# Reordering the prefix, the first body tile and the weight fold of a hybrid recurrent decoder block on eight cores

**Profiler page.** How to read it: one execution, slowest core, us unless ns; L and a number is a source line. 1 busy time by engine, 2 the same in 40 slices (tenths; PEclk the granted TensorE clock), 3 DMA queues, 4 the chain that set the end, 5 groups by cost and what they waited for, 6 DMA issues and landing times.

```text
span 1112.2 us, 17407 instructions; the slowest of 8 cores (1106.8 to 1112.2 us)
## 1 busy us (share of the span) xinstructions
PE 970.5 (87%) x4783; PEld 462.0 (42%) x4872; DVE 442.2 (40%) x716; ACT 387.8 (35%) x743; POOL 421.0 (38%) x433
## 2 busy tenths in 40 slices
PE   1868989649879988669999999999999999999996
PEld 0324644324344443334444444444444444444443
DVE  2378423813835727552534433311111111111345
ACT  2366534425435334353655422211111111111343
POOL 3755046246365464501222455433322333333210
PEclk9989999879989998778999999999999999999998
DMA  9999430290130022200500473001800400000224
GB/s 169 293 200 201 73 60 1 86 205 23 48 105 1 1 77 76 39 1 23 130 2 1 76 126 65 1 1 23 130 1 1 77 1 1 1 1 2 76 77 152
DMA packets 16598, 72.94 MB, mean 66 GB/s; under 512 B 2560, under 2 KB 4736, under 8 KB 12032
## 3 DMA queue, kind: packets, MB, share of 16 engines
q0 software_dynamic: 4896, 32.70, 18.3%
q1 hardware_dynamic: 11616, 39.13, 10.7%
HBM read 89.85 MB, written 14.68 MB: 94 GB/s over the span
## 4 chain that ended last, share of the span: by engine, by line
PE 70%; DVE 10%; issue 7%; DMA 5%; ACT 4%; POOL 2%; DVEq 0%; another core or an unknown queue 0%; ACTq 0%; SPq 0%; POOLq 0%
PE psum L349 28%; PE psum L705 19%; PE psum L639 4%; PE psum L657 3%; PE psum L344 3%; PE psum L564 3%; DVE sb_scr L1146 3%; DMA sb_wreg<-w_out 2%; PE psum L363 2%; DMA sb_xt<-xp 2%; DVE sb_scr L1305 2%; PE psum L486 1%; PE psum L438 1%; PE psum L760 1%; DVE sb_scr L1180 1%
## 5 line engine op out<-in xcount | busy, mean ns | idle before, releaser
L349 PE MATMUL psum<-sb_scr,sb_wreg 128*128 128x512 bf16 x1287 | 304.2, 387 | 20.1 <-DVE sb_scr L1146 10.5
L1294 DVE TENSOR_TENSOR sb_xt<-sb_xt,psum 128x512 f32<-128x512 f32 x184 | 124.2, 685 | 338.2 <-PE psum L705 284.3
L1563 POOL TENSOR_TENSOR sb_scr<-sb_xt 128x512 bf16<-128x512 f32 (+1 forms) x132 | 141.8, 1091 | 220.3 <-PE psum L344 151.3
L1731 POOL TENSOR_TENSOR sb_scr<-sb_scr 128x512 bf16<-128x512 f32 x128 | 132.5, 1042 | 243.1 <-ACT sb_scr L1100 243.1
L349 PEld LDWEIGHTS psum<-sb_scr,sb_wreg 128*128 128x128 bf16 x1312 | 128.9, 99 | 179.2 <-issue 34.4
L1100 ACT ACTIVATE sb_scr<-psum 128x512 f32<-128x512 f32 x128 | 76.4, 597 | 348.3 <-PE psum L349 328.6
L705 PE MATMUL psum<-sb_scr,sb_wreg 128*128 128x512 bf16 x723 | 161.9, 379 | 0.9
L1146 DVE SCALAR_TENSOR_TENSOR sb_scr<-sb_xt,sb_gains,psum 128x512 bf16<-128x512 f32 x128 | 86.8, 741 | 71.2 <-ACT psum L799 71.2
L705 PEld LDWEIGHTS psum<-sb_scr,sb_wreg 128*128 128x128 bf16 x736 | 71.9, 98 | 87.3 <-issue 1.6
L344 PE MATMUL psum<-sb_scr,sb_ones 128*128 128x512 bf16 (+1 forms) x152 | 55.6, 399 | 40.9 <-POOL sb_scr L1563 29.7
L639 PE MATMUL psum<-sb_wreg,sb_scr 128*128 128x512 bf16 x251 | 60.5, 393 | 1.1 <-issue 0.9
(11 more groups left out here) (144 smaller groups left out, 1047.7 us busy)
## 6 DMA issues: line engine op xcount, KB each, us to landing
sb_wreg<-w_ff POOLq DMA_DIRECT2D x12, 1024.0 KB, 13.4
sb_xt<-xp SPq DMA_DIRECT2D x16, 512.0 KB, 14.4
sb_xt<-x SPq DMA_DIRECT2D x16, 512.0 KB, 13.9
y<-sb_xt SPq DMA_DIRECT2D x16, 512.0 KB, 3.3
sb_wreg<-w_in POOLq DMA_DIRECT2D x5, 1024.0 KB, 18.9
sb_scr<-w_ff POOLq DMA_DIRECT2D x4, 1024.0 KB, 16.2
sb_wreg<-w_xk POOLq DMA_DIRECT2D x2, 1024.0 KB, 16.1
sb_scr<-w_xv POOLq DMA_DIRECT2D x2, 1024.0 KB, 18.9
```

Of the source, the lines that this page charges most:

```text
L349: ins = pe.matmul(bank[b], w[:, kc, c0:c0 + 128], src[:, kc, :], start=(kc == 0), stop=(kc == 7))
L1294: v.tensor_tensor(x[:, dc, :], x[:, dc, :], bank[b], ALU.add).then_inc(s_res, 1)
L1563: p.tensor_tensor(sq_at(n, kc)[:, 0:w], src[:, kc, :], src[:, kc, :], ALU.mult).then_inc(s_sq, 1)
L1731: p.tensor_tensor(uT[c % 2][:, fc, :], r, r, ALU.mult).then_inc(s_u, 1)
```

**Timings so far.**

| | us |
|---|---|
| median of 3 runs | 1115.49 |
| lowest, highest | 1112.37, 1116.08 |
| the profiled execution's own time | 1113.76 |
| its span on the slowest core (core 2) | 1112.2 |
| spans of the eight cores | 1106.8 to 1112.2 |
| busy: PE, DVE, ACT, POOL | 970.5 (87%), 442.2 (40%), 387.8 (35%), 421.0 (38%) |
| PE on the chain that ended last | 70% |

**Reference program.**

```python
D_MODEL, BATCH, SEQ, CHUNK, MEM_LEN, D_FF = 1024, 4, 4096, 64, 256, 4096   # 4 heads of 128 keys, 128 values
POOL_WINDOWS = (2, 4, 8, 16)

def reference(x, mem, ...):
    h = rmsnorm(x, norm_mix_g)
    q_pre, f_pre, i_pre, g_pre, p = split(einsum('bsd,de->bse', h, w_in))      # five blocks of 512 columns
    f = lb + (1.0 - lb) * sigmoid(f_pre)
    # S_t = diag(f_t) S_{t-1} + (1 - f_t) v_t^T,  o_t = S_t^T q_t   (v = i_pre), chunkwise
    o = hgrn2_chunkwise(silu(q_pre), 1.0 - f, i_pre, log(f))
    o = o * rsqrt(mean(o * o) + EPS) * hgrn_norm_g
    o_a = o * silu(g_pre)
    o_b = multiscale_pool(p, w_pool, pool_scale)      # trailing means minus the token, 128x128 map per group
    x = x + concat(o_a, o_b) @ w_out
    hq, hm = rmsnorm(x, norm_x_g), rmsnorm(mem, norm_mem_g)
    scores = (hq w_xq)(hm w_xk)^T / 16
    x = x + softmax(scores) (hm w_xv) w_xo
    x = x + square(relu(rmsnorm(x, norm_ffn_g) @ w_ff1)) @ w_ff2
    return rmsnorm(x, final_norm_g)
```

**Change tried.**

- The norm's sums get two PSUM banks in the prefix (6 and 7 in turn), so the ring of the other prefix products has six banks instead of seven.
- Prefix tile 0 to 2: the f products of heads 0 and 1 are accumulated chunk by chunk as hT arrives (`f_chunks`); the sums of P1 stand behind all products of tile 0, those of P2 between v products of tile 1. ACT and DVE copy v and do norms in a new order; f and v weights are loaded in halves, V ahead of the second x tile, and the first tile's squares are shared by ACT and DVE.
- Body tile 0: f, v, q, g in this order; its scans, exponents and ke are computed beside the q and g products, with a second buffer for log f (`Lb0`).
- `fold_attention` does VO first and A second, and all 16 pairs go through the two staging tiles in eight spills; the squares of the next tile start ahead of the pooling windows.
- w_out is loaded in body tile 1 instead of body tile 0, and `fold` stands before the second `chain` of body 1 instead of behind the first.

```diff
+        stage = [xview(4 + 4 * i, 4096, BF16, "p (d c) -> p d c", d=2) for i in range(2)]
+        Lb0 = view(44, 4096, F32, "p (h t) -> p h t", h=2)
...
         def nb(n):
 
-            return 6 if n == "Z1" else 7
+            return 6 if n in ("P1", "P3", "m0", "Z1") else 7
 
         def nb_before(n):
 
-            return {"Z1": None, "Z2": "Z0"}.get(n, NORMS[NI[n] - 1] if NI[n] else None)
+            two = {"P0": None, "P1": None, "P2": "P0", "P3": "P1", "M": "P2", "m0": "P3", "m1": "M", "Z1": None, "Z2": "Z0"}
+            return two[n] if n in two else NORMS[NI[n] - 1]
...
-            ring = {"G": [0, 1, 2], "P": [0, 1, 2, 3, 4, 5, 6], "OB": [3, 4], "ST": [5, 6], "OS": [5, 6, 3, 4],
+            ring = {"G": [0, 1, 2], "P": [0, 1, 2, 3, 4, 5], "OB": [3, 4], "ST": [5, 6], "OS": [5, 6, 3, 4],
...
-                elif n == "P0" and kc % 2:
-                    pe.wait_ge(s_sq0, kc // 2 + 1)
+                elif n == "P0":
+                    pe.wait_ge(s_sq0d if kc % 2 else s_sq0a, kc // 2 + 1)
...
+            def f_chunks(T):
+
+                w = in_w(IN_F)
+                bb = [take(("f", T, h), "P", (s_th, 4 * T + h + 1)) for h in range(2)]
+                for kc in range(8):
+                    need_hT(f"P{T}", kc)
+                    for h in range(2):
+                        ins = pe.matmul(bank[bb[h]], w[:, kc, 128 * h:128 * h + 128], hT[T % 2][:, kc, :], start=(kc == 0),
+                                        stop=(kc == 7))
+                        if kc == 7:
+                            ins.then_inc(full[bb[h]], 1)
+                f_proj(T, 2, "P")
+                f_proj(T, 3, "P")
+
             pe.wait_ge(s_set, 1)
             for kc in range(8):
                 sums("P0", kc)
-            for i in range(3):
-                pe.wait_ge(cb_in[i], 16)
             for T in range(4):
-                need_hT(f"P{T}")
-                for h in range(4):
-                    f_proj(T, h, "P")
-                    if T < 2:
-                        sums(f"P{T + 1}", 2 * h)
-                        sums(f"P{T + 1}", 2 * h + 1)
+                if T < 3:
+                    f_chunks(T)
+                    if T == 2:
+                        for kc in range(4):
+                            sums("P3", kc)
+                else:
+                    need_hT("P3")
+                    for h in range(4):
+                        f_proj(3, h, "P")
+                        sums("M", 2 * h)
+                        sums("M", 2 * h + 1)
+                if T == 1:
+                    for i in range(3):
+                        pe.wait_ge(cb_in[i], 16)
                 if T:
                     kd_T(T - 1, 0, "P")
                 for n in range(4):
                     v_proj(T, n, "P")
-                    if T in (1, 2):
-                        sums(("P3", "M")[T - 1], 2 * n)
-                        sums(("P3", "M")[T - 1], 2 * n + 1)
                     if T and n == 1:
                         kd_T(T - 1, 1, "P")
                         prefix_states(T - 1, 0)
+                    if T == 1 and n in (0, 1):
+                        for kc in range(4 * n, 4 * n + 4):
+                            sums("P2", kc)
+                    if T == 2 and n < 2:
+                        sums("P3", 4 + 2 * n)
+                        sums("P3", 5 + 2 * n)
                     if T and n == 2:
                         prefix_states(T - 1, 1)
+                if T == 0:
+                    for kc in range(8):
+                        sums("P1", kc)
...
             def fold_attention():
                 pe.wait_ge(s_kva, 4)
                 pe.wait_ge(s_kvd, 4)
+                for half in range(2):
+                    pe.wait_ge(kv_in["xo"][half], 16)
+                for i in range(8):
+                    h, mc = divmod(i, 2)
+                    for half in range(2):
+                        b = take(("VO", i, half), "P", ((s_kvd if half else s_kva), 4 + i + 1))
+                        for e in range(2):
+                            ins = pe.matmul(bank[b], vT[:, 2 * h + e, 128 * mc:128 * mc + 128], xo_w[half][:, 2 * h + e, :],
+                                            start=(e == 0), stop=(e == 1))
+                        ins.then_inc(full[b], 1)
                 for dc in range(8):
                     if dc % 4 == 0:
...
-                        b = take(("A", dc, hp), "P", ((s_kvd if hp else s_kva), 4 + dc + 1))
+                        b = take(("A", dc, hp), "P", ((s_kvd if hp else s_kva), 12 + dc + 1))
...
-                        ins.then_inc(full[b], 1)
-                for half in range(2):
-                    pe.wait_ge(kv_in["xo"][half], 16)
-                    for i in range(8):
-                        h, mc = divmod(i, 2)
-                        b = take(("VO", half, i), "P", ((s_kvd if i % 2 else s_kva), 12 + 4 * half + i // 2 + 1))
-                        for e in range(2):
-                            ins = pe.matmul(bank[b], vT[:, 2 * h + e, 128 * mc:128 * mc + 128], xo_w[half][:, 2 * h + e, :],
-                                            start=(e == 0), stop=(e == 1))
                         ins.then_inc(full[b], 1)
...
+                if i == 0:
+                    for h in range(4):
+                        f_proj(4, h, "P")
+                    for n in range(4):
+                        v_proj(4, n, "P")
+                    for h in range(4):
+                        head("q", h)
+                        sums("m1", 2 * h)
+                        sums("m1", 2 * h + 1)
+                    for h in range(4):
+                        head("g", h)
+                    p_proj(1)
+                    fold_attention()
+                    return
...
-                if back:
-                    chain(m, 0)
-                if i == 1:
-                    fold()
...
-                    chain(m, 1)
-                    o_sums(m, 0)
+                if i == 1:
+                    fold()
+                chain(m, 1)
+                o_sums(m, 0)
...
-                    fold_attention()
-                if back:
-                    for dc in range(8):
-                        out_proj(m, dc, "OUT")
+                for dc in range(8):
+                    out_proj(m, dc, "OUT")
...
-                        if 4 * (T - 4) + h >= 2:
+                        if T > 4:
                             a.wait_ge(s_qe, 4 * (T - 4) + h - 1)
-                    a.activation(out=Lb[:, h % 2, :], in_=th[:, h, :], func=AF.Ln, scale=lsc[h], bias=lbi[h]).then_inc(s_ln, 1)
+                    a.activation(out=lb_of(T - 4, p)[:, h % 2, :], in_=th[:, h, :], func=AF.Ln, scale=lsc[h],
+                                 bias=lbi[h]).then_inc(s_ln, 1)
...
+            def exps_prefix(T, p):
+                a.wait_ge(s_ext, 2 * T + p + 1)
+                for h in (2 * p, 2 * p + 1):
+                    ins = a.activation(out=Dp[h], in_=Dp[h], func=AF.Exp, scale=-1.0, bias=pv[:, h:h + 1])
+                ins.then_inc(s_ed, 1)
+                if T:
+                    a.wait_ge(s_stp, 4 * (T - 1) + 2 * p + 2)
+                a.activation(out=pv[:, 4 + 2 * p:6 + 2 * p], in_=pv[:, 2 * p:2 * p + 2], func=AF.Exp).then_inc(s_exs, 1)
+
             for T in range(4):
                 for h in range(4):
                     tanh_f(T, h)
-                if T < 2:
+                a.wait_ge(s_sm, 4)
+                ln_f(T, 0)
+                if T == 0:
+                    copy_v(0, 0)
+                else:
+                    kdT_copy(T - 1, 0)
+                if T in (1, 2):
                     rs(f"P{T + 1}")
-                ln_f(T, 0)
+                ln_f(T, 1)
+                if T == 0:
+                    copy_v(0, 2)
+                    rs("P1")
+                else:
+                    kdT_copy(T - 1, 1)
                 if T:
-                    kdT_copy(T - 1, 0)
-                ln_f(T, 1)
-                if T:
-                    kdT_copy(T - 1, 1)
-                for p in range(2):
-                    a.wait_ge(s_ext, 2 * T + p + 1)
-                    for h in (2 * p, 2 * p + 1):
...
-                copy_v(T, 0)
-                copy_v(T, 2)
-                if T in (1, 2):
-                    rs(("P3", "M")[T - 1])
+                    copy_v(T, 0)
+                    copy_v(T, 2)
+                if T == 3:
+                    rs("M")
+                exps_prefix(T, 0)
+                exps_prefix(T, 1)
             b = wait_full(("halo",))
...
-            def copy_A(dcs):
-                for dc in dcs:
-                    b = wait_full(("A", dc, 0))
-                    if dc >= 4:
-                        a.wait_ge(a_out[dc // 2 % 2], 16)
-                    a.activation(out=Ast[dc // 2 % 2][:, dc % 2, 0:512], in_=bank[b], func=AF.Copy,
-                                 scale=1.0 / 16).then_inc(s_kva, 1)
-
...
+            def copy_stage():
+
+                for i in range(16):
+                    if i >= 4:
```

(232 more changed lines are left out.)

164 lines of the change are left out of this document (41 added, 123 removed).

**Estimate beforehand.** TensorE, 70% of the chain, idles about 80 us in the first 340 us, where the change acts. 1115.5 - 3 - 6 - 3 - 10 + 5 = about 1098 us, range 1086 to 1112, faster with 0.82.

**Outcome.** The kernel needs nearly the same time, 0.45% less.

| | before | after |
|---|---|---|
| median over all runs | 1113.56 | 1109.28 |
| lowest | 1110.14 | 1106.85 |
| profiled execution, its own time | 1113.76 | 1107.37 |
| span of the slowest core | 1112.2 | 1105.8 |
| mean granted clock, by core | 0.943 to 0.954 | 0.952 to 0.958 |

The ratio after to before is 0.9955, 95% interval 0.9938 to 0.9972: a gain of 3 to 7 us, faster as forecast, but about a quarter of the 17 us of the forecast. Two of the eleven runs of each kernel were over 7% slower, with the cores of one die at a lower clock, and every ratio here leaves such runs out.

What follows compares the result with a forecast made beforehand.

Steps and rivals of the forecast that it cites:

- 12 us of gain up to the norm of m0: Prefix terms: 3 us from the first tile, 6 from two norm banks, 3 from chunkwise f.
- 5 us of gain from there to the norm of m2: Body tiles: 10 us gained on w_out, 5 us lost to staging the fold's products through two tiles.
- two norm banks and chunkwise f: Prefix: two banks take 6 of 9.4 us the third tile's sums waited; chunkwise f hides 3 of 10.5 waited for hT.
- all behind 340 us is unchanged: The part of the kernel after the first 340 us is unchanged and moves as a block; no gain counted there.
- The first tile: Prefix start: f and v fill TensorE's 13.8 us wait for the second tile's squares; V's earlier load leaves 3 us gained.
- w_out and the staging: w_out, 24.7 us on the chain, lands beside next q and g: 10 us gained; eight spills through two tiles: 5 lost.
- a delay of a few us: GpSimd issues w_out after two squares and two windows; landing takes 20.3 us, perhaps a few us after TensorE reaches the fold.

**Why the forecast had the direction and not the size.**

The forecast was 17 us less (1098 from 1115.5); measured was a ratio of 0.9955 (0.9938 to 0.9972), about 5 us less. The kernel has a prefix of four tiles (P0 to P3), four body tiles (m0 to m3) and then attention (tiles X0, X1 and so on). By the places where the norms end in one pair of traces, the forecast had 12 us of gain up to the norm of m0, where the trace shows a loss of 4.9; 5 us of gain from there to the norm of m2, where it shows 4.3; and nothing behind that, where it shows 10.6. (The pair differs by 10 us in all, more than the runs do, so these are places and not sizes.)

**The direction was luck.** The forecast has no term for the reordering that made the gain. With that reordering taken out, the rest of the change, in which the forecast saw all of its gain, makes the kernel about 4 us slower. Two steps failed: the 9 us of gain for two norm banks and chunkwise f, which was a loss, and the sentence that all behind 340 us is unchanged, where most of the gain lies.

**The main cause of the gain was a reordering on GpSimd that the forecast had no term for.** In each body tile GpSimd computes pooling windows (8.9 us for the first two groups) and the squares of the next norm, which gate the ones-matmuls (sums) that TensorE runs for this norm. The change puts two squares ahead of the windows. With this alone the kernel before took 0.9934 (0.9914 to 0.9954) of its time, about 7 us less; with it taken out, the changed kernel took 1.0034 (1.0014 to 1.0054) of it, so the whole rest of the change costs about 4 us. TensorE's wait on these squares between 285 and 420 us is 7.9 and 8.1 us in the two kernels with the old order, 2.5 and 2.1 us with the new one. The step that failed here is the sentence that the part behind 340 us is unchanged and moves as a block: the trace shows 11 us of gain between the norms of the third body tile (m2) and the second attention tile (X1), and taking the new order out of the changed kernel gives 10.6 us of it back. The first of the two waits, 4.4 us, ends at 324 us and was in the forecast's own list of waits, without a place; the second, 3.5 us, ends at 398 us, and the list stopped at 340.

The other part of this gain is TensorE's clock. Between these two norms it worked at the lower of its two levels (1.2 GHz) for 32.8 us before and for 22.4 us after (median of the cores). Eight equal f products took 3.57 us at that level and 1.89 us at the higher one (2.4 GHz), so 10.4 us less of it is worth about 5 us, by an estimate from these figures. With the 5.8 us by which the waits shrank this makes up the 11 us. In the kernel before, the clock was at the lower level right behind each of the two waits. That the waits brought the clock down fits the traces and was not tried apart.

**The first tile (3 us forecast, none found).** The forecast took the longest wait on squares, 13.8 us, for a wait of the second tile's sums. It is the wait at time 0 for the first x tile. The list of waits gives no times; cut to 0 to 20 us it would have shown this. The change did start f 5.9 us sooner (20.7 against 26.6 us); halved weight loads, shared squares and the chunkwise f all act there and were not tried apart. But the second tile's norm ended at 51.9 instead of 51.3 us, so the lead was lost: TensorE waited 5.2 us for that tile's squares, and with the x loads put back ahead of V this norm ended 1.2 us sooner.

**Two norm banks and chunkwise f (9 us forecast, a loss of 5 found).** The forecast took 6 us of the 9.4 us waited for the one bank of the norms, and 3 of the 10.5 us waited for hT, the normed tile that DVE writes. The wait for the bank did go. Of the wait for hT, 8.8 us stood ahead of the very first f product and so belong to the start of the first tile. But the change also moved the sums of the next norm from among the f products to among the v products, and split the norm around DVE's v copies. DVE executes its list in order, so the second half of hT stood behind a copy that needs TensorE's last v product, and TensorE's next f products stood behind that half: a circle in which each engine waits once per tile. The norms of P2 and P3 ended 2.4 and 9.6 us later than before. With the norm put back in one piece the changed kernel took 0.9882 (0.9840 to 0.9925) of the time before, 8 us less than the change as made. So the split norm, a part of the change that the forecast has no term for, is the main cause of what was lost. Even with it mended the norm of m0 ended only 4.5 us sooner than before, the earlier start included, so the 12 us forecast for the prefix were too many as well. The Trainium skill, "PSUM — Partial Sum Buffer", section "Engine vs sequencer instructions", says that the queue of VectorE is strictly first in, first out. The trace agrees: DVE idled 2.94 us at the copy with four norm products ready behind it. Putting the x loads back ahead of V left the ratio at 0.9959 (0.9942 to 0.9975), so the order of the loads is not the cause. Chunkwise f had little to give in the third tile: its 16 products took 3.89 us with the whole norm, where all of hT was ready before they began, and 4.48 us with the split one, where they overlapped only a delay that the split itself had made. The clock adds to the loss here too: up to the norm of m0 TensorE worked at its lower level for 15.1 us before, 23.1 us after the change and 16.9 us with the whole norm.

**w_out and the staging (10 us gained and 5 lost forecast; the stage between the norms of m1 and m2 gained 5.4 us).** The net came out near the forecast, the reasons did not. I counted the w_out wait as removable by itself. It wasn't: with only the fold moved, the kernel before took 1.0018 (0.9999 to 1.0036), since the wait of 12.9 us turned into one of 14.1 us for squares of an x tile that lands only when VO has been spilled (16.2 us) and the tile loaded (10.6 us). Two nearly equal paths stood side by side, and the first hid the second: in the kernel before, w_out landed at 247.6 us and the first quarter of that x tile at 249.9. What opened the second is the staging of VO, which the forecast booked only as a cost: VO no longer lies in that x slot, so the load of the x tile is issued at 228.5 instead of 238.5 us, and GpSimd's wait for it falls from 10.6 to 1.5 us. This is read from the traces; the staging was not tried alone. And loading w_out in the second body tile, which the forecast took as a delay of a few us, is what the staging needs: with w_out issued at its old place the changed kernel took 1.0023 (1.0008 to 1.0038), because a spill behind it needed 16.7 us and TensorE waited up to 9.2 us at a time for the staging copies. The Trainium skill, "DMA: Bandwidth & Descriptors", section "Issuing engines are not separate DMA queues", says that transfers of different issuing engines run on the same 16 engines and interleave. The trace agrees: w_out is issued by GpSimd and the spill by SyncE, and one 512 KB spill took 16.7 us beside w_out, where none took more than 5.2 us without it.

**What stays open.** The second norm bank, the chunkwise f and the later place of the sums were not tried alone, nor was the ring of six product banks, though a wait of 2.6 us for one of them appeared. TensorE's new wait of 5.5 us for the norm of the memory, which the change made 19 us later, is still 5.1 us with the whole norm. The reordering of the first body tile (f, v, q, g and the second log f buffer) was not tried alone either: between the norms of m0 and m1 the changed kernel is 1.1 us slower in one pair of traces.

**What to carry to other kernels.**

Place every long wait in time before a term of the sum rests on it, and look whether a second path ends just beside the one that is to be removed: removing a 12.9 us wait gave nothing while another of 14.1 us stood behind it. On an engine that executes in order, work that gates the bottleneck goes ahead of work that doesn't (here two squares ahead of 8.9 us of windows), and never behind an operation that waits for the bottleneck itself (here half a norm behind the copy of the last v product). A small edit at the end of a long diff can be worth more than its headline, so go through all parts that a loop repeats. And a wait of TensorE can cost more than its length: count also how long it works at the lower clock around it.

**What was not expected of the hardware.**

A 512 KB spill took 16.7 us to land when two 1 MB converting loads had been issued 6 us before it by another engine; without them none of the eight spills took more than 5.2 us. The small transfer had no precedence.

The granted clock took a real part in a change that only moves waits. Right behind a wait of 3.96 us eight f products took 3.57 us, at a granted clock of 0.50, and the same eight took 1.89 us in the kernel without that wait. The mean over the whole run hides this: by core it is 0.943 to 0.954 before and 0.952 to 0.958 after.
